# Router on turned, unnormalised x in a two-layer mixture-of-experts trunk; low parts of the tokens on GpSimd

### What does this kernel compute?

```python
x = x + g1 * y                                      # y: output of the mixer
h = _rmsnorm(x, norm_g[i, 1]) * (1 + sc2) + sh2     # x * rsqrt(mean(x*x) + EPS) * g, then adaLN
x = x + g2 * _grouped_moe(h, router_w, router_b, w_gate_up, w_down)

def _grouped_moe(h, ...):                           # t: h as (256, 1024)
    scores = sigmoid(t @ router_w)                  # 16 experts in 4 groups of 4
    biased = scores + router_b
    # group with the highest sum of its two best; inside it the top 2 experts
    w = sel / sum(sel)                              # sel: their scores without router_b
    # y = sum over experts: gate * ((silu(t @ w_gate) * (t @ w_up)) @ w_down)
```

### What does the change do?

The router's weights are multiplied by the modulation's scale once per layer (`scale_router`), and by its shift; the latter is summed over the rows by one product with ones and a reduction (`spread_router_bias`, `sum_router_bias`), which gives a bias for each expert. TensorE turns x itself. ScalarE and VectorE copy the turned x out of PSUM, and the products with the scaled weights give raw logits by expert, which are copied, turned, multiplied by the reciprocal root of each token and added to the bias; ScalarE takes the sigmoid of them. The root of the first tile is taken before the copies and that of the second after them. GpSimd subtracts for the low parts of `xn` instead of VectorE. The gate sum of layer 1 (`sum_gate(11, 4)`) and its store go ahead of the last mixer products. The number of filler products is set anew. In layer 1 the turned x, logits and places use other banks.

```diff
...
+        router_scaled = area[:, 7936:8192].rearrange("p (w k e) -> p w k e", w=2, k=KC)
...
+            def turn_x(layer):
+
+                for t in range(TT):
+                    pe.wait_ge(x_ready, 2 * TT * layer + t + 1)
+                    for k in range(KC):
+                        last = pe.transpose(ps[:, 4 * layer + k // 2, (k % 2) * SEQ + t * P:(k % 2) * SEQ + (t + 1) * P],
+                                            x[:, t, k * P:(k + 1) * P], ident)
+                        if t == TT - 1 and k % 2:
+                            last.then_inc(xn_turned, 1)
+
+            def spread_router_bias(layer):
+
+                pe.wait_ge(router_ready, layer + 1)
+                pe.matmul(ps[:, 6, 0:KC * N_EXPERTS], ones[:, :], router_scaled[:, 1, :, :].rearrange("p k e -> p (k e)"),
+                          start=True, stop=True).then_inc(bias_spread, 1)
...
             for kp in range(8):
                 m = M_RET_OUT + kp
                 pe.wait_ge(piece_low_s, kp + 1)
+                if kp == 7:
+                    spread_router_bias(0)
                 dense_rows(m, *rows_of_piece(kp % 2), 0, kp == 7, 4).then_inc(w_used, 1)
...
-                keep_going(7, 9)
-                turn_xn(stage)
+                logits_bank, place_bank, idle_bank = (4, 5, 7) if layer == 0 else (0, 1, 3)
                 if layer:
                     pe.wait_ge(gate_stored, 4)
-                for k in range(KC):
-                    pe.wait_ge(h_act if k < 4 else h_dve, (4 * layer if k < 4 else 12 * layer + KC) + k % 4 + 1)
-                    last = pe.matmul(ps[0:N_EXPERTS, 4, 0:SEQ], router_w[:, k, :], h_moe[:, k, :], start=(k == 0), stop=(k == KC - 1))
+                keep_going(7, 3)
+                turn_x(layer)
+                keep_going(idle_bank, 1)
+                for pair in (0, 2, 1, 3):
+                    pe.wait_ge(h_act if pair < 2 else h_dve, (2 * layer if pair < 2 else (KC + 2) * layer + KC) + pair % 2 + 1)
+                    for k in (2 * pair, 2 * pair + 1):
+                        last = pe.matmul(ps[0:N_EXPERTS, logits_bank, 0:SEQ], router_scaled[:, 0, k, :], h_moe[:, k, :],
+                                         start=(k == 0), stop=(k == KC - 1))
                 last.then_inc(logits_done, 1)
-                keep_going(7, 1)
-                pe.wait_ge(scores_by_expert, layer + 1)
+                pe.wait_ge(raw_taken, layer + 1)
                 for t in range(TT):
-                    last = pe.transpose(ps[:, 5, (t + 1) * N_EXPERTS:(t + 2) * N_EXPERTS], scratch[0:N_EXPERTS, 0, t * P:(t + 1) * P],
-                                        ident[0:N_EXPERTS, 0:N_EXPERTS])
+                    last = pe.transpose(ps[:, place_bank, (t + 1) * N_EXPERTS:(t + 2) * N_EXPERTS],
+                                        scratch[0:N_EXPERTS, 0, t * P:(t + 1) * P], ident[0:N_EXPERTS, 0:N_EXPERTS])
                 last.then_inc(scores_ready, 1)
-                keep_going(7, 5)
+                keep_going(idle_bank, 8)
 
...
-                keep_going(7, 2)
+                keep_going(idle_bank, 3)
...
                     pe.wait_ge(piece_low_s, 8 + n + 1)
+                    if n == 11:
+                        sum_gate(11, 4)
+                        spread_router_bias(1)
                     dense_rows(mixer_m("out", n // 4, n % 4), *rows_of_piece(n % 2), 0, n == 11).then_inc(w_used, 1)
-            sum_gate(11, 4)
...
+            def root_of(stage, t):
+
+                if stage:
+                    act.wait_ge(x_ready, TT * (stage - 1) + t + 1)
+                act.activation(xn[:, t, :], x[:, t, :], ACT.Square, accum_out=ssq[:, t:t + 1]).then_inc(squares_done, 1)
+                act.wait_ge(squares_done, 2 * stage + t + 1)
+                act.activation(std[:, t:t + 1], ssq[:, t:t + 1], ACT.Sqrt, scale=1.0 / D, bias=eps[:, :]).then_inc(std_ready, 1)
...
             def experts(layer):
                 m0 = M_MOE[layer]
                 stage = 2 * layer + 1
-                square_and_root(stage)
-                for t in range(TT):
+                def high_tokens(t):
+
                     act.wait_ge(xn_ready, TT * stage + t + 1)
                     act.copy(xn_high[:, t, :], xn[:, t, :]).then_inc(xn_high_s, 1)
-                h_of(stage, h_moe, False)
-                act.wait_ge(logits_done, layer + 1)
-                act.activation(scratch[0:N_EXPERTS, 0, 0:SEQ], ps[0:N_EXPERTS, 4, 0:SEQ], ACT.Sigmoid).then_inc(scores_by_expert, 1)
+
+                act.activation(warm[:, stage:stage + 1], eps[:, :], ACT.Sqrt)
+                root_of(stage, 0)
+                for pair in range(2):
+                    act.wait_ge(xn_turned, 4 * stage + pair + 1)
+                    act.copy(h_moe[:, 2 * pair:2 * pair + 2, :],
+                             ps[:, 4 * layer + pair, :].rearrange("p (k n) -> p k n", k=2)).then_inc(h_act, 1)
+                root_of(stage, 1)
+                act.activation(warm[:, 4:5], eps[:, :], ACT.Sigmoid)
+                high_tokens(0)
+                act.wait_ge(logits_ready, layer + 1)
+                act.activation(rt[:, 15, :], rt[:, 14, :], ACT.Sigmoid).then_inc(sigmoid_done, 1)
+                high_tokens(1)
...
+            def low_tokens(layer):
+
+                for t in range(TT):
+                    pool.wait_ge(xn_high_s, TT * layer + t + 1)
+                    pool.tensor_tensor(xn_low[:, t, :], xn[:, t, :], xn_high[:, t, :].bitcast(F32), ALU.subtract).then_inc(xn_low_s, 1)
+
             for job, kp in ada_parts:
                 if (job, kp) == (8, 0):
+                    low_tokens(0)
                     add_outputs(0)
                 if (job, kp) == (11, 0):
                     mix_rows_plus_bias(0, GM_HALF // P)
                 add_ada(job, kp)
+            low_tokens(1)
             add_outputs(1)
 
...
+            def root_back(stage, t):
+
+                dve.wait_ge(std_ready, TT * stage + t + 1)
+                link(dve.reciprocal(rstd[:, t:t + 1], std[:, t:t + 1]))
+
+            def scale_tile(t):
+
+                dve.tensor_scalar(xn[:, t, :], x[:, t, :], rstd[:, t:t + 1], None, ALU.mult).then_inc(xn_ready, 1)
...
+            def scale_router(layer):
+
+                dve.wait_ge(columns_stored, 4 * layer + 4)
+                for to, which in ((0, 3), (1, 2)):
+                    ins = dve.tensor_tensor(router_scaled[:, to, :, :], router_w,
+                                            mod[:, layer, which, :].unsqueeze(2).to_broadcast([P, KC, N_EXPERTS]), ALU.mult)
+                ins.then_inc(router_ready, 1)
+
+            def sum_router_bias(layer):
+
+                dve.wait_ge(bias_spread, layer + 1)
+                link(dve.tensor_reduce(router_bias[:, :], ps[:, 6, 0:KC * N_EXPERTS].rearrange("p (k e) -> p e k", k=KC), AX_X, ALU.add))
...
             for kp in range(8):
+                if kp == 5:
+                    scale_router(0)
                 if kp < 7:
...
+            sum_router_bias(0)
             add_output(0, GATE_ROW[0, G1])
...
             def find_slots(layer):
 
-                b = quads(BI)
+                place_bank = (5, 1)[layer]
                 dve.wait_ge(scores_ready, layer + 1)
-                dve.tensor_copy(r(SC), ps[:, 5, N_EXPERTS:(TT + 1) * N_EXPERTS])
-                tt(r(BI).rearrange("p (t e) -> p t e", t=TT), ps[:, 5, N_EXPERTS:(TT + 1) * N_EXPERTS].rearrange("p (t e) -> p t e", t=TT),
+                for t in range(TT):
+                    experts = slice(t * N_EXPERTS, (t + 1) * N_EXPERTS)
+                    ins = dve.scalar_tensor_tensor(rt[:, BI, experts], ps[:, place_bank, (t + 1) * N_EXPERTS:(t + 2) * N_EXPERTS],
+                                                   rstd[:, t:t + 1], router_bias[:, :], ALU.mult, ALU.add)
+                ins.then_inc(logits_ready, 1)
+                dve.wait_ge(sigmoid_done, layer + 1)
+                tt(r(BI).rearrange("p (t e) -> p t e", t=TT), r(SC).rearrange("p (t e) -> p t e", t=TT),
                    router_b.unsqueeze(1).to_broadcast([P, TT, N_EXPERTS]), ALU.add)
...
                             ins = dve.tensor_scalar(sel[:, t, i, :], iota, slot_of[:, t, g:g + 1], None, ALU.is_equal)
                     ins.then_inc(done, 1)
 
-                scale_x(stage)
-                if layer:
-                    store_gate(11, 4)
-                def low_tokens(t):
-
-                    dve.wait_ge(xn_high_s, TT * layer + t + 1)
-                    dve.tensor_tensor(xn_low[:, t, :], xn[:, t, :], xn_high[:, t, :].bitcast(F32), ALU.subtract).then_inc(xn_low_s, 1)
-
-                low_tokens(0)
-                h_of(stage, h_moe, False)
-                low_tokens(1)
+                root_back(stage, 0)
+                scale_tile(0)
+                for pair in (2, 3):
+                    dve.wait_ge(xn_turned, 4 * stage + pair + 1)
+                    dve.tensor_copy(h_moe[:, 2 * pair:2 * pair + 2, :],
```

(68 more changed lines are left out.)

### Where does the old version spend its time?

How to read it: one execution, slowest core, us unless ns; L and a number is a source line. 1 busy time by engine, 2 the same in 40 slices (tenths; PEclk the granted TensorE clock), 3 DMA queues, 4 the chain that set the end, 5 groups by cost and what they waited for, 6 DMA issues and landing times.

```text
span 1070.7 us, 13295 instructions
## 1 busy us (share of the span) xinstructions
PE 1033.4 (97%) x5148; PEld 861.0 (80%) x5148; DVE 902.1 (84%) x888; ACT 656.7 (61%) x548; POOL 126.6 (12%) x92
## 2 busy tenths in 40 slices
PE   2999999999999999999999999999999999999997
PEld 1998886787888888888868898998788888888885
DVE  6988769878989989898876688677789998999986
ACT  4833355435777777777755443345567776777774
POOL 0174012000000000001002344412000000000100
PEclk9999999999999999999999999999999999999999
DMA  9967888671999989999946764747449999899992
GB/s 370 419 267 310 318 336 348 268 293 40 361 385 376 388 314 398 374 365 398 404 190 286 321 256 184 290 168 303 171 172 376 357 401 372 325 393 364 391 380 84
DMA packets 48290, 335.01 MB, mean 313 GB/s; under 512 B 5467, under 2 KB 5723, under 8 KB 8802
## 3 DMA queue, kind: packets, MB, share of 16 engines
q1 hardware_dynamic: 46786, 329.38, 78.4%
q0 software_dynamic: 576, 1.60, 0.8%
q10 hardware_dynamic: 864, 3.15, 0.7%
HBM read 330.41 MB, written 4.19 MB: 313 GB/s over the span
## 4 chain that ended last, share of the span: by engine, by line
PE 86%; DVE 7%; DMA 3%; ACT 2%; issue 2%; POOL 0%; SPq 0%; DVEq 0%; POOLq 0%
PE ps L694 32%; PE ps L414 19%; PE ps L719 16%; PE ps L499 9%; DMA ring<-stream_dram 3%; DVE ring L1253 2%; PE ps L608 2%; DVE w_low L302 2%; PE ps L473 1%; PE ps L704 1%; PE ps L861 1%; PE ps L480 1%; ACT w_high L294 1%; PE ps L552 1%; PE ps L664 0%
## 5 line engine op out<-in xcount | busy, mean ns | idle before, releaser
L302 DVE TENSOR_TENSOR w_low<-ring,w_high 128x2048 fp32r<-128x2048 f32 x260 | 605.3, 2337 | 95.5 <-ACT w_high L294 93.1
L294 ACT CAST w_high<-ring 128x2048 fp32r<-128x2048 f32 x260 | 496.1, 1913 | 205.7 <-DMA ring<-stream_dram 49.7
L694 PE MATMUL ps<-w_high,h_high 128*128 128x512 f32 x504 | 158.3, 395 | 0.0
L694 PE MATMUL ps<-w_high,h_low 128*128 128x512 f32 x504 | 156.0, 391 | 0.0
L694 PE MATMUL ps<-w_low,h_high 128*128 128x512 f32 x504 | 135.1, 390 | 0.0
L694 PEld LDWEIGHTS ps<-w_low,h_high 128*128 128x128 f32 x504 | 94.6, 188 | 20.4
L694 PEld LDWEIGHTS ps<-w_high,h_low 128*128 128x128 f32 x504 | 94.6, 188 | 20.1
L694 PEld LDWEIGHTS ps<-w_high,h_high 128*128 128x128 f32 x504 | 92.0, 188 | 17.4
L719 PE MATMUL ps<-w_high,piece_high 128*128 128x512 f32 x256 | 80.2, 392 | 0.0
L719 PE MATMUL ps<-w_high,piece_low 128*128 128x512 f32 x256 | 79.6, 390 | 0.0
L1171 POOL TENSOR_TENSOR ada_acc<-ada_acc,ring 128x1024 f32<-128x1024 f32 x16 | 52.2, 3260 | 228.5 <-DVE ada_acc L1242 160.2
(11 more groups left out here) (221 smaller groups left out, 1340.1 us busy)
## 6 DMA issues: line engine op xcount, KB each, us to landing
ring<-stream_dram SPq DMA_DIRECT2D x308, 1024.0 KB, 7.3
y_kept_dram<-scratch ACTq DMA_DIRECT2D x6, 512.0 KB, 8.1
rows<-gate_bias_dram SPq DMA_DIRECT2D x4, 512.0 KB, 9.4
x<-x_dram SPq DMA_DIRECT2D x1, 1024.0 KB, 9.8
out_dram<-xn SPq DMA_DIRECT2D x4, 256.0 KB, 2.4
area<-decay_dist_dram SPq DMA_DIRECT2D x1, 512.0 KB, 13.0
rows<-final_g_dram SPq DMA_DIRECT2D x1, 512.0 KB, 4.1
const<-const_dram SPq DMA_DIRECT2D x1, 384.0 KB, 12.2
```

Of the source, the lines that this page charges most:

```text
L294: act.copy(w_high[:, m % SPLIT], ring[:, n % RING]).then_inc(high_ready, 1)
L302: dve.tensor_tensor(w_low[:, m % SPLIT], ring[:, n % RING], w_high[:, m % SPLIT].bitcast(F32), ALU.subtract).then_inc(low_ready, 1)
L694: last = pe.matmul(ps[:, 2 * (e % 2) + h, :], a[:, k, (g % 2) * P:(g % 2 + 1) * P], w[:, m % SPLIT, kc, h * 512:(h + 1) * 512], start=(k = ...
```

### What were the times without the change?

| | before |
|---|---|
| median of 3 runs | 1073.83 us (1072.92 to 1075.68) |
| the profiled execution's own time | 1072.72 us |
| its span in the profile | 1070.7 us |
| PE busy | 1033.4 us, 97% |
| DVE busy | 902.1 us, 84% |
| ACT busy | 656.7 us, 61% |
| POOL busy | 126.6 us, 12% |

### What happened to the run time?

Change in run time: +0.58%.

| | before | after |
|---|---|---|
| median | 1074.01 us (1072.92 to 1075.68, 4 runs) | 1080.32 us (1079.81 to 1080.99, 4 runs) |
| the profiled execution's own time | 1072.72 us | 1080.50 us |
| its span | 1070.7 us | 1078.7 us |

The ratio is 1.0058, with a 95% interval of 1.004 to 1.0075: 6.3 us slower by the medians, where 2.9 us faster was forecast.

The account below looks back on a forecast made before the run. The prediction took the serial router chain ahead of each gather, with TensorE binding everything behind it, as the limit. Gains of 1.6 + 0.9 + 0.4 = 2.9 us led to 1070.9 us, range 1068.0 to 1074.0.

Parts of the forecast that it names:

- The step that failed: Layer 0 router: GpSimd subtracts the low parts at 2.40 us a tile, both ending near 252.1, before the selection near 253.2.
- The forecast's way to the slower side: Both layers: GpSimd's subtractions take 4.31 us each, gathers wait 0.8 and 1.8 us, clock loses 1.4 more; about 1078; slower 0.12.
- the two gains of 1.6 and 0.9: Shorter chain from x to the gather: 1.6 us gained in layer 0, 0.9 us left in layer 1.
- Turning raw x: Layer 0 router: square, root, reciprocal and scaling leave the way ahead of the turn; bias addition near 248.3, 1.9 us earlier.
- The gate sum ahead of the last mixer products: Layer 1: the gate sum, 1.88 us, moves ahead and delays x by about 2.1 us with the bias product.
- the sum of the other terms: Whole kernel: gains of 1.6 in layer 0, 0.9 in layer 1 and 0.4 for the clock, forecast together as 2.9 us.
- The clock: Layer 1's gather: denser filler regains 1.4 us at better than even odds, less a small layer 0 risk; counted as 0.4.

### Why was the prediction wrong?

**The cause.** GpSimd's subtractions of the low parts ran at the same time as VectorE's search for the slots, and VectorE waited; that is the main reason why the kernel took 6.3 us longer than before. The small instructions with two operands that open the search took 1.70 and 2.25 us in layer 0 instead of about 0.2 each, ending as GpSimd's two subtractions ended. With GpSimd cut to 32 of 1024 columns, and TensorE's work unchanged, they took 0.19 and 0.17 us, and the kernel 1069.49 us instead of 1080.32; so the rest of the change gained 3.8 us on the 1073.28 of the kernel before, and the collision took that back and more. Directly that is 3.58 us in layer 0, and in layer 1 the same two rows are as long, 7.2 us in all, on the chain that TensorE waits for. Beside that, the profiles of these two kernels, 12.6 us apart by their spans, differ by a lower clock in the gathers, 1.0 to 1.3 us each, by places counted at the lower clock in layer 1, 1.15 us, and by a boundary between the layers 1.4 us longer. How much of this belongs to the collision was not established: more filler gave the gathers their full clock and left the time at 1080.69 us.

**The step that failed** is "GpSimd does such a tile in 2.40 us alone, so both end near 252.1, before the selection near 253.2". The ends were nearly right (252.37), in part by luck: GpSimd began 0.3 us sooner than the forecast implies, and its first tile took 3.04 us. But GpSimd was asked only when it would be done, and VectorE's way from the bias addition to the gather was left at its length of before, 4.92 us. It took 8.49 (248.43 to 256.92). The forecast's way to the slower side had the same collision the wrong way round: GpSimd stretched to 4.31 us a tile, VectorE unharmed. Its own terms (waits of 0.8 and 1.8 us and 1.4 us of clock in each gather, on 1073.83 less the two gains of 1.6 and 0.9) give about 1076.7 us, not the 1078 that it names.

The trace of the kernel before had the warning, one engine away from the row that was read as "alone". This is VectorE's timeline around GpSimd's addition of 2.40 us at 163.82:

```profile
160.19 2.29 DVE L302 TENSOR_TENSOR w_low<-ring,w_high 128x2048 fp32r<-128x2048 f32 x1 [2.73 <-ACT w_high L294]
...
164.10 4.27 DVE L302 TENSOR_TENSOR w_low<-ring,w_high 128x2048 fp32r<-128x2048 f32 x1 [0.42 <-ACT w_high L294]
```

GpSimd began at 163.82 and kept its 2.40 us; VectorE's split (the low parts of a weight buffer), begun 0.28 us later, took 4.27 instead of 2.29. An addition at 157.60, beside which VectorE had nothing to do, took 2.40 us as well, so the forecast had GpSimd's own time right and VectorE's price at nothing. The 4.31 us of GpSimd at 169.71 is the other case: there VectorE's pair of splits, begun at 169.49, came first. In both, the one recorded second paid.

**What VectorE could still do** is seen beside GpSimd's subtractions in the kernel after: two scalings of logits out of PSUM took 0.36 us together, while the addition and the maximum, whose two operands lie in SBUF, were held. The Trainium skill, "SBUF — State Buffer", section "Who interferes with whom", states this rule: VectorE and GpSimd share a pair of ports, an instruction of VectorE with two inputs in SBUF contends with one of GpSimd that reads SBUF, and the one that issues first holds it for the whole instruction. The trace agrees: 1.70 and 2.25 us, to the end of one subtraction each. In the kernel before with only the low parts moved to GpSimd, four scalings out of PSUM beside a subtraction took 1.90 us, as long as without one.

**What held.** Turning raw x takes the normalisation off the way: the bias addition was forecast near 248.3 and started at 248.43, though the router's products ended 0.4 us later than forecast (246.67, not 246.3) and the way behind them was 0.2 us shorter: two small misses that partly cancel. With the collision cut away the gather started 11.89 us behind x in layer 0 and 11.88 in layer 1; the forecast's own times give 11.8 (241.36 to 253.2) and 11.9 (14.91, less 2.1 for the later x and 0.9 of gain). The gate sum ahead of the last mixer products delayed x in layer 1: the addition that ends x came 6.45 us later than before there, and the mixer products ahead of it 4.45, so 2.0 against the forecast 2.1. Without the collision the kernel took 1069.49 us, 0.39% less than the kernel before on the same chip, so the sum of the other terms had the right sign; with VectorE doing the subtractions itself it took 1071.22 us, 0.17% less.

**The clock** was forecast to rise in layer 1's gather by better filler and to be at small risk in layer 0. With TensorE waiting 3.24 us for the held-up search, the gather's mean clock was 0.72 in layer 0 and 0.78 in layer 1; with that wait gone, or most of it filled, it was 1.00 in both. That the new filler raises it is not shown: in the kernel before with only the low parts moved to GpSimd, and the old filler, layer 1's gather also ran at 1.00 and took 4.01 us, so the 5.4 us on which the forecast built this term were not a fixed cost of the old filler.

### What carries over to other kernels?

When work moves from VectorE to GpSimd, look at what VectorE does during the new instruction, not only at when that instruction ends: on the same memory a chain of 0.2 us instructions can wait out a 2.3 us one, and does so once for each such instruction. Moving the same work to a time in which VectorE isn't on the critical path cost nothing measurable (1073.07 against 1073.28 us with that part alone), and keeping it on VectorE at 1.2 us a tile was better than handing it over here. To price an overlap, read both engines' rows of the same moment in the trace; the one that waits shows no idle time, only a longer instruction.

### What did the runs show of the hardware?

- A held VectorE instruction shows as busy: 1.70 us for 32 elements a partition, with no wait in the row. GpSimd pays too: with 32 columns its first subtraction, recorded from 246.65, took 0.93 us and ended just behind a VectorE scaling of 246.73 to 247.46; the second, beside small VectorE instructions alone, took 0.25. In the kernel after its first whole tile, recorded 0.09 us ahead of the same scaling, took 3.04 us and the second 2.34. So where recorded starts lie this close, the earlier one need not be the one that goes first.
- TensorE's clock fell after a wait of 3.24 us ahead of short products (0.50 while layer 1's places were counted), and came back within the gather, where a pair of products went from 0.63 to 0.40 us. A wait of some 0.75 us ahead of the same products did not settle it: the clock in the gather was 0.68 after 0.74 us in layer 1 of the kernel before, and 1.00 after 0.77 us in layer 0 of the same kernel with the low parts on GpSimd.
- With most of the wait filled by 14 filler products instead of 8, the clock was 1.00 in the gathers. In that profile it was 0.77 at the boundary between the layers, with 4.5 us in which TensorE stood in "issue"; that the filler moved it there is not shown.
